# Differential attention's weighted sum for two query tiles at once, transposed, with the head norm summed over partitions

### Which function is being tuned?

```python
def diff_attention(q, k, v, lam, lam_init, subln_g):     # per block of 128 queries
    s = einsum('bqhcd,bkhcd->bhcqk', qi, k) * scale - slopes * dist
    p = softmax(s)
    a = p[:, :, 0] - lam * p[:, :, 1]
    o = einsum('bhqk,bkhe->bqhe', a, v)
    return rms_norm(o, subln_g) * (1.0 - lam_init)        # over the head's 128 values
def hybrid_layer(...):
    o = concatenate([o_da, o_na]) * silu(gate)
    return x + einsum('bse,ed->bsd', o, w_out)
```

### What does the change do?

Differential attention now makes its weighted sum once per two query tiles. The transposed probabilities of both tiles lie side by side per key tile, the values are the weights, and the output comes out with head values on the partitions and 256 queries along the free axis, still without the softmax denominator. ScalarE squares it (into the tensor u_pair), TensorE multiplies the squares with a column of ones to sum them over the partitions, ScalarE adds EPS times the squared denominator, GpSimd takes the power and spreads the factor over 128 columns, TensorE transposes that, and VectorE multiplies gate, factor and output. The output transposes `turn_u`, the adding of halves, and a helper semaphore use go. The factor chain of a pair runs in the odd step behind it, that of the last pair in the group's last step. Besides, the first four of eight contraction steps of projection piece 1 move from step 1 to the end of the step before (`ahead`), in all groups.

```diff
@@ PE
             def weigh(g, t):
...
-                reached(pe, u_done, g.mixed(t))
-                if not g.na:
+                pe.wait_ge(pair_done, g.pairs(t // 2))
+                if g.na:
+                    last = weigh_pair(g, t)
+                else:
+                    spans = [b[:].rearrange("p m c -> p (m c)") for b in (pt_hi, pt_lo)]
                     for k in range(NT):
-                        at = slice((k % 4) * P, (k % 4 + 1) * P)
-                        pe.matmul(mix[:, 0:2 * P], pt_hi[:, k // 4, at], v_hl[:, k, :], start=k == 0, stop=False)
-                        last = pe.matmul(mix[:, 0:P], pt_lo[:, k // 4, at], v_hl[:, k, 0:P], start=False,
-                                         stop=k == NT - 1)
...
+                        hi, lo = (b[:, k * 2 * P:(k + 1) * 2 * P] for b in spans)
+                        out = mix[:, 0:2 * P]
+                        pe.matmul(out, v_hl[:, k, 0:P], hi, start=k == 0, stop=False)
+                        pe.matmul(out, v_hl[:, k, 0:P], lo, start=False, stop=False)
+                        last = pe.matmul(out, v_hl[:, k, P:2 * P], hi, start=False, stop=k == NT - 1)
                 last.then_inc(pv_done, 1)
+
+            def sum_pair(g, p):
+                pe.wait_ge(sq_ready, g.kind_pairs(p) + 1)
+                for a in range(2):
+                    last = pe.matmul(mix[:, 2 * P + a:2 * P + a + 1], u_pair[:, a * P:(a + 1) * P], ones[:],
+                                     start=True, stop=True)
+                last.then_inc(ssq_mm, 1)
+
+            def spread_factor(g, p):
+                pe.wait_ge(factor_wide, g.kind_pairs(p) + 1)
+                for a in range(2):
+                    last = pe.transpose(mix[:, (2 + a) * P:(3 + a) * P], rrec_wide[:, a], ident[:])
+                last.then_inc(factor_mm, 1)
...
-            def turn_u(g, t):
-                dst = turn_wait(g, "U", t)
-                pe.wait_ge(un_done, g.kind_step(t) + 1)
-                pe.transpose(dst[:, 0:P], u[:, t % 2, :], ident[:]).then_inc(turned, 1)
...
+            def ahead(g):
+                if not g.na:
+                    reached(pe, turn_freed, g.use("V", 1) + 1)
+                group_piece(g, 1, AHEAD)          # AHEAD = range(0, 4)
...
             def attend(g, behind):
...
                     parts = [range(0, 2), range(2, 5), range(5, 8)]
-                    if last_step:
-                        parts = [range(0, 2), range(2, 5), range(5, 8), ()]
+                    if t == 1:
+                        parts = [range(4, 5), range(5, 8), ()]
+                    if not g.na and t % 2 and t >= 3:
+                        sum_pair(g, (t - 3) // 2)
...
-                    if not g.na:
-                        if t >= 2:
-                            turn_u(g, t - 2)
+                    if t % 2 == 0:
+                        if g.na:
+                            turn_r(g, t - 1)
                         weigh(g, t - 1)
-                    elif t % 2 == 0:
-                        turn_r(g, t - 1)
-                        weigh(g, t - 1)
+                    elif not g.na and t >= 3:
+                        spread_factor(g, (t - 3) // 2)
                     if last_step:
                         turn_v(behind, 0)
-                        turn_v(behind, 1, 2 if g.na else 1)
-                        fill(3)
+                        turn_v(behind, 1)
                         score(behind, 1)
+                        if not g.na:
+                            sum_pair(g, PAIRS - 1)
+                        ahead(behind)
+                        if not g.na:
+                            spread_factor(g, PAIRS - 1)
...
-                    if t == NT and not g.na:
-                        turn_u(g, NT - 1)
@@ ACT
+            def sum_squared(g, t):
+                reached(act, exp_done, 2 * g.step(t) + 1)
+                act.activation(esum[:, t % 4:t % 4 + 1], rsum[:, t % 2, 0:1], ACT.Square, scale=EPS ** 0.5)
...
             def output_half(g, t):
...
-                    act.wait_ge(rrec_done, g.step(t) + 1)
-                    act.activation(u_hi[:], mix[:, 0:P], ACT.Copy, scale=rrec[:, t % 4, 0:1]).then_inc(u_half, 1)
-                    reached(act, u_done, n + 1)
-                    act.activation(u_hi[:], u[:, b, :], ACT.Square, accum_out=ssq[:, b:b + 1]).then_inc(ssq_done, 1)
+                    act.activation(u_pair, mix[:, 0:2 * P], ACT.Square).then_inc(sq_ready, 1)
+
+            def mean_square(g, p):
+                act.wait_ge(ssq_mm, g.kind_pairs(p) + 1)
+                act.wait_ge(esum_done, g.kind_step(2 * p + 1) + 1)
+                for a in range(2):
+                    slot = (2 * p + a) % 4
+                    last = act.activation(msq[:, a:a + 1], mix[:, 2 * P + a:2 * P + a + 1], ACT.Identity,
+                                          bias=esum[:, slot:slot + 1], scale=1.0 / P)
@@ POOL
+            def normalise(g, p):
+                n = g.kind_pairs(p)
                 pool.wait_ge(msq_done, n + 1)
+                pool.tensor_tensor(rms[:], msq[:], power[:, 0:2], ALU.pow).then_inc(rms_done, 1)
                 pool.wait_ge(rms_done, n + 1)
+                pool.tensor_copy(rrec_wide[:], rms[:].unsqueeze(2).to_broadcast([P, 2, P])).then_inc(factor_wide, 1)
@@ DVE
-            def output(g, t):
-                b, n = t % 2, g.mixed(t)
-                dve.wait_ge(u_half, n + 1)
-                dve.scalar_tensor_tensor(u[:, b, :], mix[:, P:2 * P], rrec[:, t % 4, 0:1], u_hi[:], ALU.mult, ALU.add)
...
+            def gated(g, p):
+                n, cols = g.kind_pairs(p), pair_cols(False, 2 * p)
+                dve.wait_ge(factor_mm, n + 1)
+                dve.wait_ge(gate_silu, 2 * g.group() + p // 2 + 1)
+                dve.scalar_tensor_tensor(gate[:, cols], mix[:, 2 * P:4 * P], sgain[:, bass.ds(g.l, 1)], gate[:, cols],
+                                         ALU.mult, ALU.mult).then_inc(factor_in, 1)
+                dve.wait_ge(factor_in, n + 1)
+                dve.tensor_tensor(gate[:, cols], mix[:, 0:2 * P], gate[:, cols], ALU.mult).then_inc(pair_done, 1)
```

More of the change, by code:

```diff
@@ L96, in uses @@
                 use(("R", t // 2 - 1), False)
-            if not na and t >= 2:
-                use(("U", t - 2), False)
         return order, split
@@ L112, in hybrid_encoder @@
     PAIRS = NT // 2
-    MIXES = DA_G * NT + NA_G * PAIRS
+    MIXES = GROUPS * PAIRS
+    AHEAD = range(0, 4)
     SPAN = 5 * 2 * P
@@ L142, in mixed, with kind_pairs @@
         def mixed(self, t):
-            if self.na:
-                return self.l * MIXES + DA_G * NT + self.i * PAIRS + t // 2
-            return self.l * MIXES + self.kind_step(t) - self.l * DA_G * NT
+            return self.pairs(t // 2)
         def pairs(self, p):
-            return (self.l * NA_G + self.i) * PAIRS + p
+            return self.group() * PAIRS + p
+        def kind_pairs(self, p):
+            return (self.l * DA_G + self.i) * PAIRS + p
         def tiles(self, t):
@@ L158, in use @@
             first = DA_G * len(ORDER[False]) if self.na else 0
[L159 to L162, removed]
+            at = ORDER[self.na][key]
             return self.l * ORDERS + first + self.i * len(ORDER[self.na]) + at
@@ L283, in pair_part @@
             later = t % 2 and INNER[t]
+            if not na:
+                return buf[:].rearrange("p m c -> p (m c)")[:, 0:2 * S].rearrange("p (s q) -> p s q", q=2 * P)\
+                    [:, 4 * c:4 * c + 4, tile_of]
             if c == 2:
@@ L383, in hybrid_encoder @@
         u_done = sem("u_done")
-        ssq_done = sem("ssq_done")
+        esum_done = sem("esum_done")
+        sq_ready = sem("sq_ready")
+        ssq_mm = sem("ssq_mm")
         msq_done = sem("msq_done")
         rms_done = sem("rms_done")
-        un_done = sem("un_done")
+        factor_wide = sem("factor_wide")
+        factor_mm = sem("factor_mm")
+        factor_in = sem("factor_in")
         tails_zero = sem("tails_zero")
@@ L474, in store_half @@
             def store_half(g, hf, t):
[L476 to L479, removed]
+                sp.wait_ge(pair_done, g.pairs(t // 2) + 1)
                 sp.dma_start(mixed_dram[bass.ds(g.g * P, P), half(hf)], gate[:, half(hf)]).then_inc(mixed_out[hf], 16)
@@ L497, in attend @@
                             load_chunk(g.l * CPL + 4 * GROUPS + 1)
-                        sp.wait_ge(row_freed, g.l * (NT - 1) + i + 1)
+                        for hf in range(2):
+                            reached(sp, mixed_out[hf], 16 * (g.l * (GROUPS - 1) + i + 1))
+                        sp.wait_ge(row_freed, g.group() * (NT - 1) + i + 1)
                         sp.dma_start(f32(h_lo[:, i, :]), mixed_dram[i * P:(i + 1) * P, :])\
@@ L595, in widen @@
                 pool.wait_ge(rrec_done, g.step(t) + 1)
-                if t % 2 == 0 and (t or before):
+                if t == 0 and not before.na:
+                    pool.wait_ge(factor_mm, before.kind_pairs(PAIRS - 1) + 1)
+                elif t % 2 == 0:
```

(59 more changed lines are left out.)

52 lines of the change are left out of this document (16 added, 36 removed).

### What did one profiled run look like?

One profiled execution on the slowest core, in us unless ns is written; L12 is line 12 of the kernel. 1 busy time (PEld: TensorE's weight loads), 2 busy tenths in 40 slices (PEclk: granted clock), 3 DMA queues, 4 the chain that ended last, 5 costly groups with the idle time before them and its releaser, 6 DMA issues. The chain is left out here.

```text
span 1519.9 us, 24890 instructions
## 1 busy us (share of the span) xinstructions
PE 1452.2 (96%) x8288; PEld 1187.2 (78%) x8288; DVE 907.8 (60%) x1892; ACT 698.8 (46%) x1338; POOL 508.6 (33%) x498
## 2 busy tenths in 40 slices
PE   7899999999999999889999999999999999997994
PEld 6687887878787878678887878788878888886874
DVE  6467676776656565663436766777665555557323
ACT  5345554554544444542515555545554444455330
POOL 2233333243423232302643242423342323231261
PEclk9999999999999999999999999999999999999997
DMA  6500100012111201301210100001112111121012
GB/s 200 118 29 22 48 21 35 35 35 55 40 52 42 59 35 59 132 15 42 69 42 29 36 35 35 21 28 41 53 35 61 42 52 41 52 80 73 32 53 111
DMA packets 39249, 79.45 MB, mean 52 GB/s; under 512 B 18832, under 2 KB 18832, under 8 KB 39184
## 3 DMA queue, kind: packets, MB, share of 16 engines
q1 hardware_dynamic: 39184, 78.60, 15.9%
HBM read 66.57 MB, written 15.96 MB: 54 GB/s over the span
## 5 line engine op out<-in xcount | busy, mean ns | idle before, releaser
L884 PE MATMUL proj<-h_hi,w_hi 128*128 128x512 f32 x1184 | 502.0, 424 | 22.9 <-DVE h_lo L1197 10.3
L886 PE MATMUL proj<-h_hi,w_lo 128*128 128x512 f32 x1184 | 467.6, 395 | 0.0
L885 PE MATMUL proj<-h_lo,w_hi 128*128 128x512 f32 x1184 | 464.2, 392 | 0.0
L884 PEld LDWEIGHTS proj<-h_hi,w_hi 128*128 128x128 f32 x1184 | 223.4, 189 | 97.9 <-issue 51.1
L886 PEld LDWEIGHTS proj<-h_hi,w_lo 128*128 128x128 f32 x1184 | 223.0, 188 | 51.7
L885 PEld LDWEIGHTS proj<-h_lo,w_hi 128*128 128x128 f32 x1184 | 224.6, 190 | 34.5
L1288 DVE CUSTOM_DVE_ANT_0 prob<-scores,inner 128x1024 f32<-128x1024 f32 (+1 forms) x192 | 204.3, 1064 | 50.0 <-PE scores L920 47.2
L1296 DVE TENSOR_TENSOR pt_lo<-turn,pt_hi 128x512 fp32r<-128x512 f32 (+1 forms) x208 | 138.9, 668 | 143.8 <-ACT pt_hi L750 143.5
L750 ACT ACTIVATE pt_hi<-turn 128x512 fp32r<-128x512 f32 (+1 forms) x208 | 120.8, 581 | 225.9 <-PE turn L977 225.9
L558 POOL TENSOR_TENSOR w_lo<-w_raw,w_hi 128x1024 fp32r<-128x1024 f32 x78 | 188.8, 2420 | 106.0 <-ACT w_hi L708 105.9
L776 ACT ACTIVATE prob<-prob,nm,escale_now 128x1024 f32<-128x1024 f32 x128 | 158.1, 1235 | 0.4 <-DVE nm L1292 0.4
(11 more groups left out here) (159 smaller groups left out, 2224.1 us busy)
## 6 DMA issues: line engine op xcount, KB each, us to landing
w_raw<-chunks SPq DMA_DIRECT2D x81, 512.0 KB, 3.2
mixed_dram<-gate SPq DMA_DIRECT2D x28, 256.0 KB, 2.1
edge<-bias_dram SPq DMA_DIRECT2D x32, 224.0 KB, 3.8
h_lo<-mixed_dram SPq DMA_DIRECT2D x14, 512.0 KB, 8.2
xt<-x_t SPq DMA_DIRECT2D x8, 512.0 KB, 9.3
bias_dram<-bias_rows SPq DMA_DIRECT2D x16, 240.0 KB, 5.8
out_t<-prob SPq DMA_DIRECT2D x6, 512.0 KB, 3.0
out_t<-gate SPq DMA_DIRECT2D x2, 512.0 KB, 3.0
```

The source lines that it names most:

```text
L884: pe.matmul(dst, a_hi, b_hi, start=start, stop=False)
L885: pe.matmul(dst, a_hi, b_lo, start=False, stop=False)
L886: return pe.matmul(dst, a_lo, b_hi, start=False, stop=stop)
```

### What were the times without the change?

| | |
|---|---|
| median of 3 runs | 1527.42 us (1525.89 to 1529.27) |
| profiled execution, own time | 1521.68 us |
| its span | 1519.9 us |
| TensorE matmul busy | 1452.2 us, 96% |
| VectorE busy | 907.8 us, 60% |
| ScalarE busy | 698.8 us, 46% |
| GpSimd busy | 508.6 us, 33% |
| mean granted TensorE clock | 0.988 |

### What was expected?

TensorE was taken to set the time where the change acts. Savings of 25.6 us (weighted sum) and 7 (group's end), less 6 (small work) and 3 (first step), gave 24 us: 1503 us predicted, between 1494 and 1514.

### What happened to the run time?

The edit cost 1.2% of the run time.

The changed kernel takes 1545.18 us (median of 4, 1544.44 to 1545.56) against 1528.07 us: a ratio of 1.0117, 95% interval 1.0101 to 1.0133. It is 17 us slower, where 24 us faster was predicted.

A forecast was written before the change was run, and what follows sets the result against it.

The forecast's parts named there:

- An item off TensorE's queue: Differential attention, TensorE busy all 60 us from 250 to 310 us: matters only if it starts to make TensorE wait.
- The weighted sum: TensorE, per pair of query tiles: 24 products of 256 columns, 2.88 us against 3.68; saves 0.80 us, 25.6 us in all.
- The small work: TensorE, per pair: about 0.3 us goes, about 0.5 us comes; net 0.2 us, 6 us given back.
- The group's end: TensorE's waits for normalised output, value halves and gate (6.0, 2.5, 1.5 us), filled by four projection steps: 7 us saved.
- A thin first step: Step 1, about 3.5 us without four projection steps: second tile's maximum, exponential and mix may arrive late, 3 us lost.
- The way to the other side: First step waits 2 us in 16 groups, one-column products and factor 0.5 us more per pair: 1533 us; chance of slower 0.04.

### Why was the prediction wrong?

The main cause: the changed kernel makes TensorE wait for VectorE, about 6.5 us in a differential group and 4.5 us in the first group of each layer, some 48 us over the 8 groups, and that is more than everything the change saves. Two moves in VectorE's program order alone (the gating of a pair later; the next group's maxima ahead of the last gating), with no instruction of TensorE's changed, took it from 1545.2 to 1516.5 us, in ratios to the kernel before from 1.0117 to 0.9939, so from slower to faster. These moves took the waits of steps 1, 4, 6 and 8 away; those of step 2, 18 us of the 48, no run took away without another wait in their place.

How it comes about. TensorE has one bank for transposed probabilities in these groups, so its second transposes wait until VectorE has taken the low part of the first (what is left of the transposed values when the high part, which ScalarE writes, is subtracted). VectorE takes it behind the maxima of the next tile's scores, and in program order those stand behind whatever ended the step before. Before, every step of TensorE ended with 1.97 us of weighted sum, which gave VectorE time for its tail (the mix of the two probabilities, the projection piece, the gating); it idled 0.2 to 1.0 us ahead of the maxima in steps 3 to 8. The change puts the sums of two tiles into the even step. The odd step ends without one, and at just that end stand 0.9 us of gating. The maxima began 0.95 us later than in the kernel before, measured from the first score product (2.83 us against 1.88), and TensorE's second transposes came 0.7 us late. So steps 4, 6 and 8 lasted 11.81, 11.81 and 12.83 us. With the gating moved behind the first low part of the next step, where VectorE waits for ScalarE anyway, they lasted 11.06, 11.06 and 12.00 us, and the kernel took 1528.1 us, 17 us less. At the group's start VectorE idled 3.17 us for the head norm's last factor (transposed by TensorE) ahead of maxima that it could have made; with these two the other way round step 1 fell from 10.85 to 8.88 us and the kernel took 1533.7 us, 11.5 us less. That the same amount of VectorE work is harmless while the cover is there was shown on the kernel before: 0.93 us of useless work at the end of VectorE's steps 3, 5 and 7 of each differential group, ahead of its taking of the weighted sum, made its time 1527.15 against 1525.03 us, ratio 1.0013 (0.9999 to 1.0027).

Point by point:

- "An item off TensorE's queue matters only if it starts to make TensorE wait." The principle was right, and was then not followed through. The prediction looked for such a wait in the first step only. This is the step of the prediction that failed, in two parts: it put the waits of the first steps at 3 us, where they came to 30 us (below), and it put those of steps 4, 6 and 8 at nothing, where they came to 18 us (17 us less with the gating moved). It treated the middle of a group as bound by TensorE before and after, since TensorE was 100% busy in two windows. Busy TensorE said nothing of how near the next engine was. The kernel before had its low part ready 0.17 us before TensorE wanted it (a low part begun at 225.67 that lasts 0.68 us, transposes at 226.52). An engine busy 60% of the span was one short delay from the critical path.
- The weighted sum shrinks by 0.80 us a pair. Right: 24 products at 0.12 us, 2.87 us against 3.68 us. With the second entry into the sum that goes it is 0.98 us (3.94 to 2.96 us).
- The small work costs about 0.5 us, net 0.2 us a pair. Too low by the trace, about right in the kernel's time. The sums over the partitions take 0.47 us and the factor's transposes 0.31 us, each up to the start of the next instruction; what goes, the entry and the two output transposes (0.03 us each), is 0.2 us. By the trace that is a net of 0.56 us a pair, 18 us in place of 6. But with the new small work left out the reordered kernel took 1499.85 us in place of 1516.47: 16.6 us, or 0.52 us a pair, for what was forecast at 0.5 us. So the miss of the total does not lie here.
- The group's end gains 7 us. About right for the waits themselves: those for the normalised output (6.0 us) and the gate (1.5 us) are gone, while that for the value halves stayed (2.5 us before, 2.4 after). The contraction steps brought none of it in the end: with them put back into the first step, and the rest of the change kept, the kernel took 1544.24 us. The second and third neighbourhood group of a layer gained 0.65 us in their first step (8.14 to 7.49 us), which the sum did not have apart; with the contraction steps put back it was still 7.53 us. What went there is a wait of 0.4 us for the value halves, and which edit took it away is not shown; the last group of each layer, which has no projection to fill with, took 3.7 us more in layer 0, and that has no shown cause.
- A thin first step costs 3 us. Here the mechanism was named and the size was off by ten: steps 1 and 2 wait 2.0 and 2.2 us in a differential group (step 1 not in the first of a layer), 30 us in all. The step is not the whole cause. The 2.0 us of step 1, 12 us in all, went when VectorE made the maxima first, with the step as thin as before. The 2.2 us of step 2 stayed, and went when the four contraction steps were put back into step 1 (13.26 to 11.2 us); but then TensorE stood 1.9 us for the factor, and the kernel took 1544.24 us, no less than with them.
- The way to the other side was a first step 2 us late in 16 groups, with small work dearer by 0.5 us a pair, 1533 us. Its terms do not add up to that: 32 us of waits in place of 3, and 16 us for 32 pairs, on top of 1504 us make 1549 us. Of the two, the waits came in about that amount, 30 us, but in steps 1 and 2 of the 8 differential groups and in none of the neighbourhood groups; the small work was not dearer by 0.5 us (0.52 us in all in the kernel's time, 0.78 us by the trace, against 0.5). That the measured 1545 us lies near 1549 us is luck, since a third part, which neither forecast had, stands in the place of the dearer small work: 2.35 us a group in steps 4, 6 and 8. With it and the 30 us the prediction's own sum, 1504 us, comes to 1504 + 27 + 18 = 1549 us, 4 us over the measured time.

The sum as it should have been, per differential group: 83.35 us before; less 2.7 us for TensorE's work (80.7 us, the step lengths without waits, the norm's small work in them; for step 2 an estimate from step 4); plus 2.0 us in step 1, 2.2 us in step 2, and 2.35 us in steps 4, 6 and 8: 87.2 us, the length measured. Eight groups lose 31 us by that against a repeat of the second group, and less by the trace of the whole stages, 24 us, since the first group of each layer started slowly in the kernel before too (14.5 and 12.3 us for its first step, 12.1 and 8.4 us after). The medians differ by 17 us and the profiled executions by 24; the 7 us between lie for the most part in the profiled execution of the kernel before, 6 us under its median, and why that one was quicker is not shown.

The Trainium skill, Perfetto Trace Analysis, section Optimization Strategies under the DMA part, says that when the matmul engine idles waiting for others, the engines that block it are what to work on. The runs agree: 29 us (1545.2 to 1516.5) came from VectorE's order. Its section Identifying the Most-Contended Engine would have you begin with the engine of highest occupancy, and judge TensorE by its matmul rate and the share of its weight loads rather than by its busy matmuls. Here that was TensorE either way (matmuls 94 to 96%, weight loads 76 to 78% of the span), while the loss came from VectorE's order, at 58% busy.

### What carries over to other kernels?

When work of the limiting engine is gathered from every step into every second one, list what the other engines did behind it in the steps that lose it, and compare that tail with what is left of the step; an average busy share of 60% hides this. Ask for the slack of each hand-over in steady state (when was the buffer free, when was it wanted), and put late work of an in-order engine where it already waits for someone else. A wait for a long round trip should stand behind whatever that engine could do meanwhile.

### What did the runs show of the hardware?

- A one-column product in plain float32 with the squares as weights is issued twice: 64 products appear as 128 matmuls with 128 weight loads of 190 ns. Two products held TensorE for 0.47 us, as long as four 256-column products of float32r.
- In float32r a product of 256 columns costs 0.12 us from start to start, and a pair of 256 and 128 columns 0.23 us: halving the moving side from 256 to 128 gained nothing. Each of these products has a weight load of its own, and no run shows which of the two sets the pace. Products of 512 columns start 0.23 us apart. The Trainium skill, TensorE: Matmul & The Clock Gate, section Back-to-back issue gap, gives 131 ns for sustained 512-column products and, by its formula for an isolated one, about 216 ns; for these float32r products the trace shows 230 ns, near the second, and the measurement decides.
- A wait of TensorE costs more than its listed idle time: waits listed as 0.53 and 0.54 us made their step 0.75 us longer (11.81 against 11.06 us). A product listed as 0.39 us lets the next start after 0.23 us, which accounts for 0.16 us of that.
